# A decoder layer on eight cores: the third up unit's low parts between the norm's quarters, and FFN sums 512 and 512 columns wide

### What does this kernel compute?

```python
def layer_norm(x, g, b):
    mu = jnp.mean(xf, -1, keepdims=True)
    var = jnp.mean(jnp.square(xf - mu), -1, keepdims=True)
    y = (xf - mu) * lax.rsqrt(var + LN_EPS)
    return y * g + b
...
    h = layer_norm(alpha * h + mix, ln1_g[l], ln1_b[l])
    ff = jnp.square(jax.nn.relu(h @ w_up[l])) @ w_down[l]
    h = layer_norm(alpha * h + ff, ln2_g[l], ln2_b[l])
```

### Which lines change?

Three edits. First, DVE makes up2's two low parts (`split_half`) between the norm's quarters: the first half ahead of the low part of the fourth quarter, the second half behind it. PE's idle matmuls go from three to two. Second, `down(j)` for the first seven chunks issues each pass as 512 and 512 columns into banks 6 and 7, and no longer 512, 256 and 256 into banks 6, 7 and 1. Third, the last chunk is a function of its own, `down_last`: its first part goes on in bank 6, its two quarters start anew in banks 0 and 1 (DOWN_BANK). What bank 7 holds by then is added to alpha times h by one more DVE instruction, which signals `chunks_added`, and the quarters are added to that by `tensor_tensor`.

```diff
-    SUM_BANK = (6, 7, 1)
+    SUM_BANK, DOWN_BANK = (6, 7, 1), (6, 0, 1)
...
+    def down_part(i):
+        return ps[:, DOWN_BANK[i], 0:SUM_PARTS[i].stop - SUM_PARTS[i].start]
...
-        for name in ("up0", "up1", "up2"):
+        for name in ("up0", "up1"):
             split(U[name])
 
         def moments(n, rest, done_units, dst):
...
+                if n == 1 and i > 0:
+                    dve.wait_ge(chunks_added, 1)
+                    dve.tensor_tensor(dst[:, cols], dst[:, cols], down_part(i), ALU.add).then_inc(z_ready, 1)
+                else:
+                    dve.scalar_tensor_tensor(out=dst[:, cols], in0=rest[:, cols], scalar=ALPHA, in1=sum_part(i),
+                                             op0=ALU.mult, op1=ALU.add).then_inc(z_ready, 1)
...
+        split_half(U["up2"], 0)
         normed_low(len(QUARTERS) - 1)
+        split_half(U["up2"], 1)
...
         split(U[f"down{2 * FC - 1}"])
+        dve.wait_ge(unit_done, U[f"down{2 * FC - 3}"] + 1)
+        dve.scalar_tensor_tensor(out=final[:, HALF:D_MODEL], in0=h[:, HALF:D_MODEL], scalar=ALPHA, in1=ps[:, SUM_BANK[1], :],
+                                 op0=ALU.mult, op1=ALU.add).then_inc(chunks_added, 1)
         moments(1, h, len(UNITS), final)
...
         pe.wait_ge(gated, 4)
-        for _ in range(3):
+        for _ in range(2):
...
         def down(j):
+
+            stat_hi, stat_lo = u_hi[j % 2], u_lo[j % 2]
             pe.wait_ge(u_lo_ready, j + 1)
...
-                done = wide_product(f, range(len(SUM_PARTS)), u_hi[j % 2], u_lo[j % 2], n, t, j == 0 and f == 0, False)
+                weights_ready(n, t)
+                for i, (stat, part) in enumerate(((stat_hi, hi_of), (stat_hi, lo_of), (stat_lo, hi_of))):
+                    for half, cols in enumerate(halves):
+                        done = pe.matmul(ps[:, SUM_BANK[half], :], stat[:, f, :], down_columns(part, n, t, cols),
+                                         start=j == 0 and f == 0 and i == 0,
+                                         stop=half == 1 and j == FC - 2 and f == HT - 1 and i == 2)
...
+        def down_last():
+
+            stat_hi, stat_lo = u_hi[(FC - 1) % 2], u_lo[(FC - 1) % 2]
+            pe.wait_ge(u_lo_ready, FC)
+            for i, cols in enumerate(SUM_PARTS):
+                for f in range(HT):
+                    n, t = U[f"down{2 * (FC - 1) + f // 2}"], f % 2
+                    weights_ready(n, t)
+                    done = product([down_part(i)], stat_hi[:, f, :], stat_lo[:, f, :], [down_columns(hi_of, n, t, cols)],
+                                   [down_columns(lo_of, n, t, cols)], i > 0 and f == 0, f == HT - 1)
```

More of the change, by code:

```diff
@@ L488, in layer @@
     z_ready = sem("z_ready")
+    chunks_added = sem("chunks_added")
     stats_ready = sem("stats_ready")
@@ L1184, in moments @@
                     dve.wait_ge(unit_done, done_units)
-                dve.scalar_tensor_tensor(out=dst[:, cols], in0=rest[:, cols], scalar=ALPHA, in1=sum_part(i),
-                                         op0=ALU.mult, op1=ALU.add).then_inc(z_ready, 1)
+                if n == 1 and i > 0:
[4 more added lines that the diff above has]
+                                             op0=ALU.mult, op1=ALU.add).then_inc(z_ready, 1)
                 dve.wait_ge(z_ready, len(SUM_PARTS) * n + i + 1)
@@ L1567, in _ @@
         pe.wait_ge(gated, 2)
[L1569 to L1588, removed]
         def out_product(k, parts):
@@ L1661, in turn_hidden, with down_columns @@
             done.then_inc(u_turned, 1)
+        def down_columns(part, n, t, cols):
+            at = t * D_MODEL + cols.start
+            return part(n)[:, at // HALF, at % HALF:at % HALF + cols.stop - cols.start]
         def down(j):
+            stat_hi, stat_lo = u_hi[j % 2], u_lo[j % 2]
             pe.wait_ge(u_lo_ready, j + 1)
@@ L1666, in down @@
                 pe.wait_ge(z_ready, len(SUM_PARTS))
-            if j == FC - 1:
-                parts_apart(u_hi[j % 2], u_lo[j % 2], U[f"down{2 * j}"], 0, HT)
-                return
             for f in range(HT):
                 n, t = U[f"down{2 * j + f // 2}"], f % 2
-                done = wide_product(f, range(len(SUM_PARTS)), u_hi[j % 2], u_lo[j % 2], n, t, j == 0 and f == 0, False)
+                weights_ready(n, t)
[4 more added lines that the diff above has]
+                                         stop=half == 1 and j == FC - 2 and f == HT - 1 and i == 2)
                 if t == 1:
@@ L1676, in down @@
                     turn_hidden(FC - 1)
+        def down_last():
[7 more added lines that the diff above has]
+                                   [down_columns(lo_of, n, t, cols)], i > 0 and f == 0, f == HT - 1)
+                    if i == len(SUM_PARTS) - 1 and t == 1:
+                        done.then_inc(unit_done, 1)
+                if i < len(SUM_PARTS) - 1:
+                    done.then_inc(sum_part_done, 1)
         up(0)
@@ L1681, in _ @@
                 up(j + 1)
-            down(j)
+                down(j)
+        down_last()
     ctx.close()
```

### What did one profiled run look like?

The page is one execution under the profiler, slowest core; times in us unless marked ns, Lnnn a source line. Parts: engine busy times, 40 slices in busy tenths (PEclk is TensorE's granted clock), DMA queues, the critical chain, the costliest instruction groups (busy, mean ns, idle before and its releaser), DMA issues.

```text
span 319.2 us, 4335 instructions; the slowest of 8 cores (312.0 to 319.2 us)
## 1 busy us (share of the span) xinstructions
PE 307.7 (96%) x1564; PEld 257.5 (81%) x1564; DVE 254.6 (80%) x378; ACT 215.1 (67%) x333; POOL 45.1 (14%) x55
## 2 busy tenths in 40 slices
PE   8899999999999999999999999999999999999991
PEld 3588888999998887788878776867988888888891
DVE  2379679997776799999979987969967878679486
ACT  3466485566469598989699965339865958659430
POOL 4003000053021312854370000000000000000000
PEclk9988888999889999999999988898888888889998
DMA  7996689016763086313929999999999999950001
GB/s 166 297 345 236 235 242 336 29 68 201 231 227 131 0 284 243 134 71 104 319 99 310 308 343 337 344 349 340 339 327 312 331 340 341 334 223 2 0 0 66
DMA packets 14949, 71.37 MB, mean 224 GB/s; under 512 B 1424, under 2 KB 1696, under 8 KB 8528
## 3 DMA queue, kind: packets, MB, share of 16 engines
q1 hardware_dynamic: 14624, 70.36, 66.1%
q0 software_dynamic: 304, 0.74, 0.8%
HBM read 70.57 MB, written 0.52 MB: 223 GB/s over the span
## 4 chain that ended last, share of the span: by engine, by line
PE 83%; DVE 8%; DMA 4%; ACT 1%; issue 1%; POOL 1%; SPq 0%; DVEq 0%
PE ps L1260 57%; PE ps L1308 7%; PE ps L1461 4%; PE ps L1448 4%; PE ps L1595 3%; DMA x_raw<-x_t 2%; DVE w_lo L960 2%; PE ps L1433 2%; DMA w_raw<-w_q 2%; DVE cx_raw L996 1%; PE ps L1424 1%; PE ps L1660 1%; PE ps L1629 1%; DVE pt_lo L1102 1%; DVE k_slc L968 1%
## 5 line engine op out<-in xcount | busy, mean ns | idle before, releaser
L960 DVE TENSOR_TENSOR w_lo<-w_raw,w_hi 128x1024 fp32r<-128x1024 f32 (+3 forms) x126 | 139.3, 1151 | 18.8 <-ACT w_hi L726 17.9
L726 ACT ACTIVATE w_hi<-w_raw 128x1024 fp32r<-128x1024 f32 (+3 forms) x126 | 117.1, 983 | 12.5 <-DMA w_raw<-w_q 7.4
L1260 PE MATMUL ps<-w_hi,turned_hi 128*128 128x512 f32 (+1 forms) x76 | 32.2, 423 | 0.4 <-DVE turned_lo L1213 0.4
L1260 PE MATMUL ps<-w_hi,turned_lo 128*128 128x512 f32 (+1 forms) x76 | 31.0, 408 | 0.0
L1260 PE MATMUL ps<-w_lo,turned_hi 128*128 128x512 f32 (+1 forms) x76 | 31.0, 407 | 0.0
L1102 DVE TENSOR_TENSOR pt_lo<-ps,pt_hi 128x512 fp32r<-128x512 f32 (+1 forms) x32 | 21.2, 684 | 2.8 <-ACT pt_hi L826 2.6
L1260 PE MATMUL ps<-w_hi,u_hi 128*128 128x256 f32 (+1 forms) x96 | 23.1, 339 | 0.0
L1260 PE MATMUL ps<-w_lo,u_hi 128*128 128x256 f32 (+1 forms) x96 | 22.9, 337 | 0.0
L1260 PE MATMUL ps<-w_hi,u_lo 128*128 128x256 f32 (+1 forms) x96 | 22.9, 336 | 0.0
L1260 PEld LDWEIGHTS ps<-w_hi,u_hi 128*128 128x128 f32 x96 | 18.2, 208 | 2.4 <-DVE u_lo L1231 0.5
L1260 PE MATMUL ps<-w_hi,xh 128*128 128x256 f32 (+3 forms) x56 | 19.4, 347 | 0.0
(11 more groups left out here) (193 smaller groups left out, 670.3 us busy)
## 6 DMA issues: line engine op xcount, KB each, us to landing
w_raw<-w_up SPq DMA_DIRECT2D x16, 1024.0 KB, 15.7
w_raw<-w_down SPq DMA_DIRECT2D x16, 1024.0 KB, 15.2
w_raw<-w_gate SPq DMA_DIRECT2D x8, 1024.0 KB, 7.1
w_raw<-w_q SPq DMA_DIRECT2D x4, 1024.0 KB, 7.3
w_raw<-w_cmp_w SPq DMA_DIRECT2D x4, 1024.0 KB, 6.2
w_raw<-w_branch SPq DMA_DIRECT2D x4, 1024.0 KB, 5.9
w_raw<-w_out SPq DMA_DIRECT2D x4, 1024.0 KB, 13.4
x_raw<-x_t SPq DMA_DIRECT2D x7, 512.0 KB, 13.0
```

The costliest lines, as they stand in the source:

```text
L726: act.activation(hi_of(n)[:, tiles], unit(w_raw, RAW_SLOT, n)[:, tiles], ACT.Copy).then_inc(w_hi_ready, 1)
L960: dve.tensor_tensor(lo_of(n)[:, tiles], unit(w_raw, RAW_SLOT, n)[:, tiles], hi_of(n)[:, tiles], ALU.subtract).then_inc(w_lo_ready, 1)
L1260: done = pe.matmul(to, stat, moving[columns], start=first and n == 0, stop=last and n == 2)
```

### How fast was the old version?

| | |
|---|---|
| median of 3 runs | 321.06 us (320.09 to 321.9) |
| profiled execution | 321.02 us, span 319.2 us on its slowest core (core 3) |
| spans of cores 0 to 7 | 316.8, 318.4, 317.1, 319.2, 317.5, 315.3, 313.9, 312.0 us |
| median span and granted TensorE clock | die 0: 317.7 us, 0.907; die 1: 314.6 us, 0.926 |
| busy on core 3 | PE 96%, DVE 80%, ACT 67%, POOL 14% |
| DMA | 71.37 MB in the span, mean 224 GB/s |

### Did it help?

Change in run time: -0.35%.

| | before | after |
|---|---|---|
| median | 320.8 us (318.94 to 322.49, 30 runs) | 319.46 us (318.69 to 321.4, 29 runs) |
| ratio to before | | 0.9965, 95% interval 0.9948 to 0.9983 |
| profiled execution | 321.02 us, span 319.2 on core 3 | 319.12 us, span 317.3 on core 1 |
| span of core 1, of core 3 | 318.4, 319.2 us | 317.3, 315.2 us |
| die 0, median span and clock | 317.7 us, 0.907 | 316.5 us, 0.907 |

The ratio makes 1.1 us less (0.5 to 1.7 by its interval), the medians 1.34. Of the two profiled executions that of after counts as a slow one, its dies 1.1% apart where before's were 1.0% apart; core 1's mean clock was 0.909 and 0.907, and I compare core 1 with core 1. Core 3 differs by 4.0 us, but 3.0 of them lie ahead of the first changed instruction: its first idle matmul stood at 205.82 us and is at 202.83 now, in one execution each.

What follows compares the result with a forecast made beforehand. The prediction took PE to bound the kernel, its FFN pace hanging on the granted clock. FFN sums 0.83 and norm 0.36 made 1.19 us less on 321.02, so 319.8 us, range 318.2 to 321.9.

Steps and rivals of the forecast that it cites:

- N: Time from PE's first idle matmul in the norm to down(0)'s first matmul; the norm's forecast on core 3 was 0.36 us less.
- F: Time from down(0)'s first matmul to down's last matmul; the sums' forecast on core 3 was 0.83 us less.
- The FFN sums: Seven chunks, 84 groups: two matmuls for three save 0.020 us each at 1.00, 0.0059 at 0.81; 0.83 us in all.
- The norm: Norm up to down(0) on core 3: PE starts 0.55 us earlier, VectorE becomes late, 0.36 us less arrives at down(0).
- Step (b): In the norm: with two idle matmuls, first transposes start at 208.35 not 208.97, PE's first product at 209.8 not 210.33.
- Step (c): In the norm: VectorE fits up2's halves, 2.27 us, into idle times of 1.19, 0.52, 0.31; PE waits some 0.4 at down(0).
- Step (a): Norm's three sums on VectorE: they wait for PE, so taking up2's low parts from ahead gives at most 0.1 us.
- What costs nothing: End of kernel: VectorE's new sum, 0.69 us, fits its idle time, some 0.4 left; the end takes what it took.
- (1): Rival: VectorE finds no idle time in the norm, PE starts down(0) 1.7 us late; 321.9 us, chance 0.07.
- (2): Rival: the norm gives nothing, the wait at down(0) only passes from PE to VectorE; 320.2 us, chance 0.13.
- (3): Rival: denser matmuls hold core 3 at 0.81 longer, from 287 to 312 us; 321.8, in full 323.7 us, chance 0.12.
- (4): Rival: core 3 gets 8 to 11 us at clock 1.00 between 218 and 283 us; 318.3 us, chance 0.16.

Runs made afterwards that it cites:

- c_before: The kernel before, unchanged, run again for its trace on another chip; the kernel before took 308.5 to 309.0 us on three such chips.
- c_after: The changed kernel, unchanged, run on the same chip as c_before: 306.24 us, ratio 0.9901 to the kernel before.
- e2: Only the sums' edits against the kernel before (512 and 512 columns; up2's place and three idle matmuls as before): 308.31 us, ratio 0.998.
- e3: Two idle matmuls for three against the kernel before, nothing else changed, up2 in its old place: 309.54 us, ratio 1.0021.

### Why was the prediction right, point by point?

The forecast was 1.19 us less, to 319.8; measured were 1.1 by the ratio, to a median of 319.46, within 0.5% as it said. How near it came is in part luck. On core 3, for which it was worked out, the forecast was 0.36 in N and 0.83 in F, and measured were 0.19 and 0.93, with 0.60 of the latter from 4 us at a higher clock; on core 1, without such a stretch, it was 0.42 and 0.62.

**The FFN sums,** forecast 0.83 on core 3, gave 0.62 on core 1, whose clock was the same in both traces but for 0.2 us. The mechanism stood and the term at 1.00 was mis-sized. At 1.00, I had a group at 0.020 less, from 0.455 for two matmuls. That was the best stretch: after has 0.455 in one stretch and 0.4625 in the next. A whole chunk on the other chips went from 11.56 to 11.36 us, which over 12 groups is 0.0167. At 0.81 the chunk went from 13.20 to 13.13, 0.0058 per group, where the forecast had 0.0059. With 24 and 60 groups these give 0.40 + 0.35 = 0.75. The rest is a step that the working did not have. On core 1 the clock rises from 0.81 to 1.00 at nearly the same time in both kernels, not at the same place of the work. Windows of core 1 of before:

```profile
285.00:286.00 1.00, 1.00 (x8) 0.92 (x7) 0.00 (x0) 0.39 (x1) 0.00 (x0) 0.85 0.00 0
```

And of after:

```profile
285.00:286.00 1.00, 1.00 (x6) 0.82 (x5) 0.57 (x1) 1.00 (x2) 0.00 (x0) 0.88 0.04 16
```

0.85 and 0.88 put the rise at 285.8 and 285.6 us. PE was 0.82 us further on in after (transposes at 284.88 before, 284.06 after), and the rise came only 0.2 earlier. So some 0.65 us of time that was saved came off the fast stretch: work that used to run there now ran at 0.81, and by the starts of the earlier trace rows that costs 0.65 x (1 - 0.2275 / 0.2633) = 0.09. The chunk with the rise in it shows it: 11.67 to 11.57 and not 0.20 less. 0.75 - 0.09 = 0.66, beside 0.62. This account is worked out from the two traces of core 1; no run tested it by itself. The time of the rise is no constant: on core 3 it came at 287.0 us before and at 285.4 after.

**The norm,** forecast 0.36, gave 0.42 on core 1. Step (b) held: the first transposes moved from 208.24 to 207.60, 0.64, where 0.62 was forecast. The first product moved from 209.61 to 209.02, 0.59, where 0.53 was. Step (c) held: the three idle times went, VectorE had no pause from 211.34 to u_lo, and this u_lo moved from 221.71 to 221.23, after which PE waits at down(0) (0.29 us on core 3), near the 0.4 forecast. On core 3 VectorE idled 0.30 us for ACT ahead of the third quarter's low part, as it did not before, and N fell by 0.19 only. Here it is the idle matmul that the two traces credit; no run with one of the two edits alone fell on such a chip, and their split at that clock stays open.

**Step (a) is the one that failed:** that taking up2's low parts out from ahead of the sums gives "at most 0.1 us". It was read on core 3 and holds on die 0, where the last sum followed PE's first idle matmul by 0.2 us before and after. But "the sums wait for PE" is not what its row says: no idle time stands ahead of 206.03. VectorE came from the low parts to that sum without a pause, just in time. Now it waits ahead of it (VectorE of after, core 1):

```profile
205.24 0.42 DVE L1193 SCALAR_TENSOR_TENSOR h<-xres,ps 128x256 f32<-128x256 f32 x1 [0.53 <-PE ps L1273]
```

So the kernel before had nothing in hand there, and any core on which PE came sooner paid for it. On die 1 of the same trace the sums were 0.56 to 0.73 late. N is 0.96 less there after the change (17.85 to 16.89), but how much of that is the change's is open: that die was granted 0.81 in the norm before and 1.00 after. Its cores end earlier, so this did not set the time. At full clock, on the other chips, it is the largest item of all: 1.3 us, and 2.9 where the half clock came with it. The whole change is 1.0 to 1.1% there, three times the 0.35% of the result.

**What costs nothing** did: from the start of down's last matmul to the end it took 7.08 us in both, and the new sum left 0.58 us of VectorE's idle time where some 0.4 was forecast.

**The rivals.** (1), VectorE too late by 1.7 us: the fourth quarter's low part was done at 213.36, where it was 213.97 before on this core, and u_lo moved earlier, so no. (2), nothing from the norm: no, 0.42. (3), a clock kept low for longer: no, die 0 has 0.907 before and after. (4), a stretch at 1.00 on the way: in part, 4 us and not 8 to 11, on cores 2 and 3. It is in the measured spans of those cores, and one execution of each kernel can't tell whether the change brought it. The clock was rightly the widest part of the range, but for a reason that I had not seen: the same kernel was granted 0.91 on one die in the result's trace and 0.99 in that of c_before, far more than between the two kernels.

### What carries over to other kernels?

Read the place of a change on every core and at every clock that the trace has. Work on VectorE that hides behind TensorE at 0.81 of the clock can be what TensorE waits for at 1.00, and here the cores at the lower clock, which set the time, were those that did not show it. Where one engine gets its work earlier, look for a pause on the engine that is late next, and put there just as much as fits: a half unit in 1.22 us of idle time gave 0.9 us by the traces, while moving the whole consumer forward gave half of its gain back one chunk later. Matmuls into the same sums are best issued 512 columns wide, as here, since each one saved, with its weight load, is worth 12 to 17 ns at full clock and 6 at 0.81.

### What was not expected of the hardware?

- **The granted clock differs from chip to chip.** The same kernel before took 308.5, 308.83 and 309.04 us on three chips, 317.85 on a fourth, and 320.8 in the runs of the result. With all eight cores at the same matmuls, 218 to 283 us had 0.81 in the result (core 1, above) and, on one of the three:

```profile
218.00:283.00 65.00, 65.00 (x300) 53.72 (x298) 58.45 (x53) 52.87 (x63) 0.00 (x0) 1.00 0.98 329
```

  That is after as c_after, core 1. The Trainium skill (the same page, section "Seeing it yourself") puts a die with three or more cores on dense matmuls at 13/16 of the clock; the 0.81 of the result agrees, and the 1.00 here does not, so the measurement decides. Each chip ran in one batch, so chip and hour are not told apart, and why they differ was not found out.

- **The half clock after waits of 1.30 and 0.64 us,** on five cores of eight in c_before, four in e2 and seven in e3, and not on the others with the same waits (2.15 and 0.64 in e3). It cost 1.5 us each time, 19.7 beside 18.2. What tells such cores apart is open.

- **A matmul's own price.** At 1.00 one matmul in fp32r and its weight load, fewer or more for the same columns, made 12 to 17 ns. The Trainium skill (the same page, section "Wait — 56ns, not 53.3ns?") has about 2.5 ns; an estimate for F at full clock by that figure is 84 x 2.5 ns = 0.2 us, and 1.3 were measured. The measurement decides.
